# The angle subtraction of the chunk rotations on VectorE instead of GpSimd

### What is the reference?

```python
    lam_bar = jnp.exp(lam * step)                    # complex, per group and state
    ...
    for direction, rev in ((0, False), (1, True)):
        bu = jnp.einsum('blgc,gpc->blgp', ug, b_bar[direction])
        a = jnp.broadcast_to(lam_bar[direction][None, None], bu.shape)
        _, states = lax.associative_scan(_scan_op, (a, bu), reverse=rev, axis=1)
        y = y + jnp.real(jnp.einsum('gcp,blgp->blgc', cmat[direction], states))
```

### What does the change do?

The subtraction moves from the GpSimd program to the VectorE program. In the VectorE list the subtraction for direction 0 of the next chunk stands behind both scans of the current chunk, the one for direction 1 behind `from_states` of the next chunk. The second conversion on ScalarE (integer back to float) goes; the subtraction reads the integers directly.

```diff
--- before.py
+++ after.py
@@ -231,7 +231,6 @@
     sinC = [sc.alloc("sinC0", [128, 4, NC16], F32), sc.alloc("sinC1", [128, 4, 256], F32)]
     ang = sc.alloc("ang", [128, 4, 256], F32)
     angn = sc.alloc("angn", [128, 4, 256], I32)
-    angf = angn[:].bitcast(F32)
     mm = sc.pair("mm", [128, 4, 256], F32, 4)
     Pr = sc.pair("Pr", [128, 4, 4, NC16], BF16)
     Yg = sc.pair("Yg", [128, NO], F32, NYG)
@@ -892,6 +891,11 @@
                 after("W_d", c, d)
                 tt(W[:, d, :, 1, :, :], mk[2], mk[3], ADD, "Wc", c, d)
 
+        def fraction(c, d):
+            n = NC16 if d == 0 else 256
+            v.wait_ge(act_done, act_at("turns", c, d))
+            tt(ang[:, :, 0:n], ang[:, :, 0:n], angn[:, :, 0:n], SUB, "frac", c, d)
+
         def chunk_scan(c, d):
             n = NC16 if d == 0 else 256
             cs, sn = cosC[d], sinC[d]
@@ -965,14 +969,18 @@
         after("bb_d")
         tt(v3(bbar[:, 0, :]), t0, t1, SUB, "bb_r")
         tt(v3(bbar[:, 1, :]), t2, t3, ADD, "bbar")
+        fraction(0, 0)
         to_states(0)
+        fraction(0, 1)
         from_states(0)
         to_states(1)
         for c in range(4):
             chunk_scan(c, 0)
             chunk_scan(c, 1)
             if c < 3:
+                fraction(c + 1, 0)
                 from_states(c + 1)
+                fraction(c + 1, 1)
             if c < 2:
                 to_states(c + 2)
 
@@ -1182,13 +1190,11 @@
                 at = 16 * d + 4 * c + q
                 act(ang[:, q, 0:n], sidx[:, 0:n], AF.Copy, "turns_a", c, d, q, scale=prm[:, P_F16, at:at + 1])
             after("turns_a", c, d, 3)
-            act(angn[:, :, 0:n], ang[:, :, 0:n], AF.Copy, "turns_i", c, d)
-            after("turns_i", c, d)
-            act(angf[:, :, 0:n], angn[:, :, 0:n], AF.Copy, "turns", c, d)
+            act(angn[:, :, 0:n], ang[:, :, 0:n], AF.Copy, "turns", c, d)
 
         def table(c, d):
             n = NC16 if d == 0 else 256
-            a.wait_ge(pool_done, pool_at("frac", c, d))
+            a.wait_ge(dve_done, dve_at("frac", c, d))
             if c:
                 a.wait_ge(dve_done, dve_at("P", c - 1, d))
             act(sinC[d][:], ang[:, :, 0:n], AF.Sin, "tab_s", c, d, scale=6.283185)
@@ -1402,24 +1408,14 @@
                 g.wait_ge(v_out[i], 16 * N_Q_OUT[i])
 
 
-        def fraction(c, d):
-            n = NC16 if d == 0 else 256
-            g.wait_ge(act_done, act_at("turns", c, d))
-            g.tensor_tensor(out=ang[:, :, 0:n], in0=ang[:, :, 0:n], in1=angf[:, :, 0:n], op=SUB).then_inc(
-                pool_done, pool_up("frac", c, d))
-
         for i in range(2):
             g.wait_ge(q_out[i], 16 * N_Q_OUT[i])
             g.wait_ge(k_out[i], 16 * N_Q_OUT[i])
             g.wait_ge(v_out[i], 16 * N_Q_OUT[i])
         g.wait_ge(pe_done, pe_at("u", 7, 3))
-        for c in range(4):
-            fraction(c, 0)
-            fraction(c, 1)
-            if c == 3:
-
-                g.wait_ge(pe_done, pe_at("y", 1, 7))
-                g.dma_start(out=wout_bf[:, 0:4, :], in_=wout_d[0:512, :].rearrange("(k p) f -> p k f", p=128)).then_inc(w_late, 16)
+
+        g.wait_ge(pe_done, pe_at("y", 1, 7))
+        g.dma_start(out=wout_bf[:, 0:4, :], in_=wout_d[0:512, :].rearrange("(k p) f -> p k f", p=128)).then_inc(w_late, 16)
         g.wait_ge(dve_done, dve_at("Wc", 3, 1))
         g.wait_ge(act_done, act_at("Cbf", 1))
         g.dma_start(out=wglu_bf[:], in_=wglu_d.rearrange("(k p) f -> p k f", p=128)).then_inc(w_late, 16)
```

### What does the profiler show before the change?

How to read it: one execution, slowest core, us unless ns; L and a number is a source line. 1 busy time by engine, 2 the same in 40 slices (tenths; PEclk the granted TensorE clock), 3 DMA queues, 4 the chain that set the end, 5 groups by cost and what they waited for, 6 DMA issues and landing times.

```text
span 1273.8 us, 18936 instructions; the slowest of 8 cores (1261.9 to 1273.8 us)
## 1 busy us (share of the span) xinstructions
PE 936.1 (73%) x5934; PEld 535.5 (42%) x5977; DVE 842.8 (66%) x1329; ACT 582.3 (46%) x1075; POOL 194.6 (15%) x208
## 2 busy tenths in 40 slices
PE   0306887542749456676776774999999999799997
PEld 0103444232637345363332332555555555344443
DVE  5346776599999970954555553899999999622333
ACT  3216456535363511425556553666666666411111
POOL 0000010001010100100000001454444444300000
PEclk9967999856565555666877877999999999999999
DMA  5513434650245274111223224334543433313233
GB/s 144 194 29 102 143 102 141 195 61 1 68 61 104 50 177 118 38 44 40 88 79 100 86 81 83 42 51 62 67 64 51 58 51 42 66 42 125 100 114 118
DMA packets 70769, 107.69 MB, mean 85 GB/s; under 512 B 9904, under 2 KB 50096, under 8 KB 70672
## 3 DMA queue, kind: packets, MB, share of 16 engines
q1 hardware_dynamic: 40016, 75.15, 22.0%
q0 software_dynamic: 30656, 31.34, 14.0%
HBM read 95.84 MB, written 29.50 MB: 98 GB/s over the span
## 4 chain that ended last, share of the span: by engine, by line
PE 44%; DVE 30%; issue 11%; ACT 8%; DMA 5%; SPq 1%; DVEq 1%; ACTq 0%; POOL 0%; POOLq 0%
DVE cv L679 16%; PE wide L651 12%; PE wide L639 7%; PE wide L597 6%; PE wide L504 4%; PE wide L366 4%; DVE mm L673 3%; PE wide L576 2%; DVE mm L919 2%; DMA angb<-pos 2%; PE wide L381 2%; ACT PT L1106 1%; ACT h2b L1106 1%; PE wide L566 1%; PE wide L555 1%
## 5 line engine op out<-in xcount | busy, mean ns | idle before, releaser
L639 PE MATMUL wide<-h2T,wub 128*128 128x412 bf16 (+1 forms) x1760 | 310.1, 339 | 10.5 <-DMA wub<-w_up 10.5
L679 DVE SCALAR_TENSOR_TENSOR cv<-wide,cw,cv 128x410 f32<-128x410 f32 (+1 forms) x440 | 282.2, 644 | 41.9 <-ACT cv L1106 17.8
L639 PEld LDWEIGHTS wide<-h2T,wub 128*128 128x128 bf16 x1760 | 171.2, 97 | 149.3 <-issue 13.2
L1106 ACT ACTIVATE cv<-wide,cb,cw 128x410 f32<-128x410 f32 (+1 forms) x220 | 152.4, 693 | 120.0 <-PE wide L639 119.9
L1467 POOL TENSOR_TENSOR actT<-cv,cv 128x410 bf16<-128x410 f32 (+1 forms) x110 | 116.0, 1055 | 178.0 <-ACT cv L1106 158.8
L651 PE MATMUL wide<-wdn,actT 128*128 128x512 bf16 x564 | 131.5, 385 | 4.6 <-POOL actT L1467 4.1
L673 DVE TENSOR_TENSOR x<-wide,x1r 128x512 f32<-128x512 f32 x32 | 22.0, 691 | 110.6 <-DMA x1r<-x_scr 62.9
L651 PEld LDWEIGHTS wide<-wdn,actT 128*128 128x128 bf16 x576 | 57.1, 99 | 74.4 <-issue 8.6
L543 PE MATMUL wide<-qT,kT 64*128 64x512 bf16 x100 | 34.3, 440 | 56.7 <-ACT PT L1106 39.9
L366 PE MATMUL wide<-hT,w_in_bf 128*128 128x512 bf16 x248 | 60.9, 408 | 10.7 <-DVE hT L789 9.2
L504 PE MATMUL wide<-Pr,Wc 64*128 64x136 bf16 x512 | 63.7, 316 | 0.0
(11 more groups left out here) (163 smaller groups left out, 1466.0 us busy)
## 6 DMA issues: line engine op xcount, KB each, us to landing
xt<-x SPq DMA_DIRECT2D x32, 512.0 KB, 5.4
wub<-w_up POOLq DMA_DIRECT2D x22, 512.0 KB, 10.2
xc<-x SPq DMA_DIRECT2D x17, 512.0 KB, 4.7
x_scr<-x1t POOLq DMA_DIRECT2D x17, 512.0 KB, 5.1
x1r<-x_scr SPq DMA_DIRECT2D x16, 512.0 KB, 4.0
y<-yo SPq DMA_DIRECT2D x16, 512.0 KB, 2.9
wst<-w_in SPq DMA_DIRECT2D x8, 640.0 KB, 5.1
wdn<-w_down POOLq DMA_DIRECT2D x18, 256.0 KB, 7.1
```

What stands on the lines that cost most here:

```text
L639: ins = pe.matmul(pf[:, 0:n + 2], wub[(p // 2) % 2 * 2 + gv][:, k, p % 2 * 128:p % 2 * 128 + 128], h2T[:, k, 1 + t0:3 + t0 + n], start=(k ...
L679: v.scalar_tensor_tensor(out=out, in0=a, scalar=s, in1=b, op0=op0, op1=op1).then_inc(dve_done, dve_up(*key))
L1106: a.activation(out=out, in_=in_, func=func, **how).then_inc(act_done, act_up(*key))
```

### How long did it take before?

| what | before |
|---|---|
| time, median of 3 runs | 1277.02 us (lowest 1276.86) |
| time of the profiled execution | 1275.4 us |
| its span, slowest core | 1273.8 us |
| granted TensorE clock, share of full speed | 0.825 to 0.828 on all cores |
| TensorE matmuls busy | 936.1 us (73%) |
| VectorE busy | 842.8 us (66%) |
| ScalarE busy | 582.3 us (46%) |
| GpSimd busy | 194.6 us (15%) |
| the 8 subtractions on GpSimd | 17.8 us, 2230 ns each on average, first at 250.5, last at 424.7 us |

### Faster or slower?

New time over old: 1.020, so slower.

The change made the kernel slower: 1303.97 us (median) against 1277.33 us for the kernel before, a ratio of 1.020 with a 95% interval of 1.0171 to 1.0228. That it is slower is clear; whether by more or less than 2% is not, since the interval has 2% inside it. The slowest profiled core has a span of 1298.6 us (1273.8 before).

A forecast was written before the change was run, and what follows sets the result against it. VectorE, nearly always busy, was taken to set the pace through the four chunks. +7.6 us for each of two periods, +15.9 for the last and -1.2 ahead of chunk 0 gave together +30 us: 1307 us, range 1297 to 1316.

The forecast's parts named there:

- The mechanism: State-space stage: direction 1 subtraction behind `from_states` starts table and GELUs 15.9 us later; two banks pass that to outputs and scan inputs.
- the three terms for the later chunks: State-space stage, chunks 0 to 1, 1 to 2 and 2 to 3: slower by +7.6, +7.6 and +15.9 us.
- one smaller term, ahead of chunk 0: Stretch ahead of chunk 0: +1.9 us for two subtractions, -3.1 for the end of the contention, -1.2 us.
- Chunks 0 to 1 and 1 to 2: These chunk periods: some 6 us of the 15.9 us hidden, 9.7 left, less 2.1 for scans, +7.6 us each.
- Chunk 2 to 3: Last chunk period: VectorE already waited 7.66 us for inputs, so nothing hides the delay or is gained, +15.9 us.
- The way to the other side: Outputs: TensorE, idle longer, gets full clock, catches up some 3 us per chunk; near 1298 us, within 2% (chance 0.21).
- Nothing behind the stage takes up the delay: Behind the state-space stage: no slack to take up the together +30 us.

### Why was the prediction right?

The forecast was 1307 us, slower by 30 us, and the kernel took 1304, slower by 26.6. The mechanism was right, and the three terms for the later chunks came out within 0.3 us; one smaller term, ahead of chunk 0, was 3.2 us off. The ratio to the kernel before is 1.020 (1.0171 to 1.0228), so the runs do not settle whether the loss is more or less than 2%, for which the forecast gave chances of 0.78 and 0.21. The main cause is where the subtractions stand in VectorE's list, the one of direction 1 behind 14 us of other work, not which engine does them. Three engines are chained in it:

- VectorE subtracts only after building the W matrices of the next chunk, 14 us of work. The sine table of direction 1 therefore starts 15.9 us after the scans, where it used to start 0.1 us after them.
- ScalarE has that table ahead of the eight GELUs of the current chunk. TensorE's outputs go through two PSUM banks, and only these GELUs empty them of outputs, so TensorE stops for 16.8 us after two of eight output groups (1.0 us before).
- TensorE then reaches the inputs of the next direction 1 scans too late. VectorE waits 7.8 us for them in each chunk (before, 7.7 us and only in chunk 3). In chunk 3 it also waits 14.9 us for outputs that still read its results (0.9 before).

With the same subtractions on VectorE moved forward, direction 0 between the two scans and direction 1 ahead of the W matrices, the kernel took 1272.5 us against 1277.8 before (ratio 0.995, 0.993 to 0.997). With the subtractions left on GpSimd and only made to wait, direction 0 for the scans and direction 1 for the W matrices, it took 1310.5 us (ratio 1.026). With the subtractions late but ScalarE's GELUs moved ahead of the table, 1282.1 us (ratio 1.002). In that last kernel the loss is gone from the first two chunk periods (54.3 us against 61.9 in the change), and half of it stays in the last (54.3 against 61.9, and 45.9 before), since there VectorE waits 12.4 us for the table itself. Place and order were each varied alone, and the loss follows them. The two directions' places were moved only together; how the loss divides between them is not shown.

On program order the Trainium skill, "PSUM — Partial Sum Buffer", section "Engine vs sequencer instructions", has the rule: the queues of ScalarE, VectorE and GpSimd are strict first in, first out. The traces agree: TensorE stood 16.8 us before full output banks, ScalarE sat idle for 6.5 us of that ahead of the table, and the GELUs followed only behind it.

Point by point:

- *Chunks 0 to 1 and 1 to 2, forecast +7.6 us each*: measured +7.3. The delay of table and GELUs was foretold at 15.9 us and measured 15.9, and so was that VectorE's own work hides part of it: its first direction 1 product starts 9.4 us later after the scans, so 6.5 us are hidden (6.2 in the forecast), and the scans give 2.1 back.
- *Chunk 2 to 3, forecast +15.9 us*: measured +16.0. VectorE already waited 7.7 us for TensorE there, so nothing hid the delay. It shows not as a longer wait for the inputs (7.8 us) but as the new one of 14.9 us ahead of them.
- *Ahead of chunk 0, forecast -1.2 us*: measured -4.4, the term that was mis-sized, by 3.2 us. The forecast took off 3.1 us for VectorE's operations that are slow beside a GpSimd subtraction. That is the direction 1 scans and two sums (2.1 and 1.1 us in the traces). It left out two other places: the two `bbar` sums took 2.43 us before and 1.29 after, and the four products of M beside the second subtraction 6.78 and then 4.63. That is 3.3 us more. In the means of groups such a place hardly shows. Before the change 32 products of M had a mean of 1287 ns, 32 of W, with no subtraction beside them, one of 1221 ns; 32 times the difference is the 2.1 us:

```profile
L673 DVE TENSOR_TENSOR mm<-PW,bbar 128x1024 f32<-128x1024 f32 x32 | 39.2, 1287 | 0.8
L673 DVE TENSOR_TENSOR mm<-ncraw,PW 128x1024 f32<-128x1024 f32 x32 | 37.1, 1221 | 0.8
```

- *The way to the other side, a higher granted clock for a TensorE that idles longer*: it did not come. The granted clock of the four stretches was 0.56, 0.56, 0.56 and 0.53 after, 0.58, 0.56, 0.56 and 0.54 before, close to the lower of the two levels (0.5 of full speed, 1.2 GHz). The 16 matmuls that end an output group took 1.99 us in both kernels.
- *The conversion left out*: given no price. With it put back alone in the changed kernel, the chunk periods stayed at 61.9 us and the time was 1302.7 us (one execution).
- *Nothing behind the stage takes up the delay*: so it was, 787.7 us from the end of the stage to the end of the span before, 787.3 after.

The gain that such a move can have is real but small here: the slowdown of VectorE by GpSimd's eight subtractions ends, while VectorE takes 1.9 us more per chunk. The kernel with early subtractions shows the net, -5.3 us in the stage (225.6 us against 230.9). The late place cost some 32 us on top of that (1304.0 against 1272.5).

### What carries over to other kernels?

In this kernel the price of moving an operation to a busier engine was its place in that engine's list first, and its duration second: subtractions of 0.7 and 1.2 us cost some 32 us over three chunks because the later of the two stood behind 14 us of unrelated work. Before moving a producer, look at what stands behind its consumer in program order, and how many buffers the engine after that can fill before it stops. Put the small operation that others wait for ahead of the long block that nobody waits for yet.

### What did the runs show of the hardware?

GpSimd and VectorE stood in each other's way more sharply than a mean shows. In the kernel before, VectorE's 64 scans had a longest one of 2765 ns, beside a GpSimd subtraction; after the change the longest was 689 ns. With GpSimd's subtractions late, so that none fell beside a scan, it was 685 ns. The line gives count, then min/median/max ns; first before, then after:

```profile
L919 DVE TENSOR_TENSOR_SCAN mm<-prm,mm x64: 409/658/2765, 302.0 to 475.5; 128x136 f32<-128x136 f32 x32, 128x256 f32<-128x256 f32 x32
```

```profile
L923 DVE TENSOR_TENSOR_SCAN mm<-prm,mm x64: 409/554/689, 303.4 to 505.3; 128x136 f32<-128x136 f32 x32, 128x256 f32<-128x256 f32 x32
```

One scan was held for 2.1 us, while the subtraction took 2.69 us; the eight scans together lost the same 2.1 us. The Trainium skill, "SBUF — State Buffer", section "🔬 SBUF: two separate sides", describes it so: the two engines share a pair of ports under an exclusive lock. Whichever starts first has it for its whole instruction, a GpSimd operation or a VectorE operation with two SBUF inputs or in a 2-port mode, and "the other fully blocks". The traces agree that one instruction takes the whole loss; that a lock is the reason they do not show.

For operations like these it limits the lock to two SBUF inputs on VectorE, and one place bears that out: in the kernel with late subtractions on GpSimd, the one of chunk 3 (GpSimd first, then VectorE) fell beside products that read one operand from PSUM. The subtraction took 2.35 us there and 3.38 us beside products from SBUF, and VectorE's products kept their 0.72 and 1.34 us:

```profile
469.97 2.35 POOL L1410 TENSOR_TENSOR ang<-ang,angn 128x1024 f32<-128x1024 f32 x1 [12.77 <-DVE Wc L673]
```

```profile
469.93 0.72 DVE L673 TENSOR_TENSOR mm<-wide,cosC 128x544 f32<-128x544 f32 x1
470.57 1.34 DVE L673 TENSOR_TENSOR mm<-wide,sinC 128x544 f32<-128x544 f32 x2
```

A VectorE subtraction of a float and an integer tile took as long as one of two float tiles (1.22 us for 128x1024, with the second conversion left out and with it put back).
